# Decoder step on one core: order of the sum product and of four adaLN groups in the first stage

### Which function is being tuned?

```python
shift, scale, gate = jnp.split(c @ ada_w[i] + ada_b[i], 3, axis=-1)
h = rmsnorm(x, norm_pre[i]) * (1.0 + scale[:, None, :]) + shift[:, None, :]
...
xx = jnp.concatenate([h_prev[:, None, :].astype(h.dtype), h[:, :-1]], axis=1) - h
xm = h[:, :, None, :] + xx[:, :, None, :] * mu
proj = jnp.einsum('btmd,mde->btme', xm[:, :, :4], w_in)
r, k, v, g = proj[:, :, 0], proj[:, :, 1], proj[:, :, 2], proj[:, :, 3]
xw, xa = xm[:, :, 4], xm[:, :, 5]
w_log = -jax.nn.softplus(-(w0 + jnp.tanh(xw @ w1) @ w2).astype(f32)) - 0.5
a = jax.nn.sigmoid((a0 + (xa @ a1) @ a2).astype(f32))
```

### What was edited?

The product of the sum of squares goes ahead of the first adaLN group, and VectorE normalises all eight tiles before it adds the bias of the first group. The third group is loaded into `arena` and the fourth into the second ring slot; their rows and columns go to banks of `bk` instead of `pj`. TensorE makes the third group's rows ahead of the LoRA product, turns them behind it, makes the fourth group's rows, and turns these behind the first half of projection 0. The waits follow from that.

```diff
--- before.py
+++ after.py
@@ -431,7 +431,9 @@
 
         NSTEP = TT * H
         FIRST = (0, 2, 1, 3)
-        adaw = [ring[:, 0, :], ring[:, 1, :]] + [XM[:, i, :, :].rearrange("p k n -> p (k n)")[:, 0:4096] for i in (0, 1)]
+        adaw = [ring[:, 0, :], ring[:, 1, :], arena[:, 4096:8192], ring[:, 1, :]]
+        ada_rows_at = [pj[:, 0, 0, :], pj[:, 0, 1, :], bk[:, 0, :], bk[:, 0, :]]
+        ada_cols_at = [pj[:, 1, 0, 0:36], pj[:, 1, 1, 0:36], bk[:, 1, 0:36], bk[:, 1, 64:100]]
         MIXED = ((4, 2), (5, 3), (0, 0), (1, 1), (3, 3), (2, 2))
 
         def mixed(mu, k):
@@ -479,6 +481,8 @@
                 if i == 2:
                     sp.dma_start(shin, d["shiftT"]).then_inc(s_l1, 16)
                     sp.dma_start(lora1, d["lora1"]).then_inc(s_l1, 16)
+                if i == 3:
+                    sp.wait_ge(s_ada_mm, 2)
                 sp.dma_start(adaw[i], d["ada"][g]).then_inc(s_ada[i], 16)
 
             def pair_weights(m):
@@ -496,9 +500,9 @@
                 src = d[name][g]
                 sp.dma_start(ring[:, SLOT[n], 0:src.shape[1]], src).then_inc(s_w[SLOT[n]], 16)
 
-            for m in range(2):
-                sp.wait_ge(s_ada_mm, 1 + m)
-                pair_weights(m)
+            pair_weights(0)
+            sp.wait_ge(s_ada_mm, ADA_FIRST)
+            pair_weights(1)
             for m in range(PAIRS):
                 if m == PAIRS - 1:
                     load(0)
@@ -580,17 +584,17 @@
                 act.wait_ge(s_ada_mm, i + 1)
                 if i >= 2:
                     act.wait_ge(s_adt, i - 1)
-                mark(A(arow[i % 2], pj[:, 0, i % 2, :], ACT.Identity), s_adr)
+                mark(A(arow[i % 2], ada_rows_at[i], ACT.Identity), s_adr)
 
             def first_inputs(i):
                 act.wait_ge(s_a0, i + 1)
                 for k in range(4 * i, 4 * i + 4):
                     mark(A(R1[:, k, 0:T], R1[:, k, 0:T], ACT.Identity, scale=A0[:, k, 0:1], bias=mod[:, M_SH0 + k, 0:1]), s_ha)
 
-            first_ada_rows(0)
             act.wait_ge(s_ms, 1)
             then(A(stat, stat, ACT.Ln))
             mark(A(stat, stat, ACT.Exp, scale=-0.5), s_rstd)
+            first_ada_rows(0)
             first_ada_rows(1)
             first_inputs(0)
             first_ada_rows(2)
@@ -977,29 +981,29 @@
 
             def first_ada(i):
                 pe.wait_ge(s_ada[i], 16)
-                if i >= 2:
-                    pe.wait_ge(s_adr, i - 1)
-                else:
-                    pe.wait_ge(s_bz, 1)
+                if i == 2:
+                    pe.wait_ge(s_ms, 1)
+                if i == 3:
+                    pe.wait_ge(s_adr, 3)
                 w = adaw[i].rearrange("p (k e) -> p k e", k=KT)
-                ada_half(pj[:, 0, i % 2, :], w, 0)
-                ada_half(pj[:, 0, i % 2, :], w, 1).then_inc(s_ada_mm, 1)
+                ada_half(ada_rows_at[i], w, 0)
+                ada_half(ada_rows_at[i], w, 1).then_inc(s_ada_mm, 1)
 
             def first_ada_turn(i):
                 pe.wait_ge(s_adr, i + 1)
-                if i >= 2:
-                    pe.wait_ge(s_ada_out, i - 1)
-                ada_columns(pj[:, 1, i % 2, :], arow[i % 2]).then_inc(s_adt, 1)
-
-            first_ada(0)
+                if i == 3:
+                    pe.wait_ge(s_ada_out, 3)
+                ada_columns(ada_cols_at[i], arow[i % 2]).then_inc(s_adt, 1)
+
+            pe.wait_ge(s_bz, 2)
             pe.wait_ge(s_sq, 3)
             for a in range(2):
                 last = mm(bk[:, a, 0:HALF], ones[:, :], R2[:, 0, a * HALF:(a + 1) * HALF], start=True, stop=True)
             last.then_inc(s_ss, 1)
-            first_ada_turn(0)
-            for i in range(1, ADA_FIRST):
+            for i in range(2):
                 first_ada(i)
                 first_ada_turn(i)
+            first_ada(2)
 
             def lora_hidden(half):
 
@@ -1024,9 +1028,14 @@
                         if m >= 1:
                             pe.wait_ge(s_ra, 7 * m - 1)
                         else:
-                            pe.wait_ge(s_ada_out, ADA_FIRST)
-                    if e == 1 and m >= 1:
-                        pe.wait_ge(s_ra, 7 * m)
+                            pe.wait_ge(s_adr, 2)
+                    if e == 1:
+                        if m >= 1:
+                            pe.wait_ge(s_ra, 7 * m)
+                        else:
+                            pe.wait_ge(s_ada_out, 2)
+                    if e == 3 and m == 0:
+                        pe.wait_ge(s_ada_out, ADA_FIRST)
                     if e == 2:
                         pe.wait_ge(s_rd, 3 * m + 1)
                     if e == 3 and m >= 1:
@@ -1291,8 +1300,13 @@
             pe.wait_ge(s_mask, 96)
             for half in range(2):
                 lora_hidden(half)
-                for e in (0, 1):
-                    project(0, e, 4 * half, 4 * half + 4)
+                if half == 0:
+                    first_ada_turn(2)
+                    first_ada(3)
+                project(0, 0, 4 * half, 4 * half + 4)
+                if half == 0:
+                    first_ada_turn(3)
+                project(0, 1, 4 * half, 4 * half + 4)
                 if half:
                     lora(0)
                 project(0, 3, 4 * half, 4 * half + 4)
@@ -1853,7 +1867,8 @@
         def _(dve):
             then, mark = counter(dve, s_dve)
             V = nc.vector
-            then(V.memset(pj[:, :, :, :], 0.0), s_bz)
+            mark(V.memset(pj[:, :, :, :], 0.0), s_bz)
+            then(V.memset(bk[:, 0, :], 0.0), s_bz)
             dve.wait_ge(s_const, 96)
 
             def add_tiles(a, b, n):
@@ -1870,7 +1885,7 @@
                 g = FIRST[i]
                 dve.wait_ge(s_adt, i + 1)
                 mark(V.tensor_tensor(mod[:, ADA_MT * g:ADA_MT * (g + 1), :],
-                                     pj[:, 1, i % 2, 0:36].rearrange("p (t n) -> p t n", n=9),
+                                     ada_cols_at[i].rearrange("p (t n) -> p t n", n=9),
                                      adab[:, ADA_MT * g:ADA_MT * (g + 1)].unsqueeze(2).to_broadcast([P, ADA_MT, 9]),
                                      ALU.add), s_ada_out)
 
@@ -1907,21 +1922,20 @@
                     mark(V.scalar_tensor_tensor(XM[:, dst, k, :], R2[:, k, :], vecs[:, V_MU + mu, k:k + 1],
                                                 R1[:, k, :], ALU.mult, ALU.add), s_xm)
 
-            first_ada(0)
             dve.wait_ge(s_ss, 1)
             then(V.tensor_scalar(two(stat), bk[:, 0:2, 0:HALF], 1.0 / D, EPS, ALU.mult, ALU.add), s_ms)
             dve.wait_ge(s_rstd, 1)
             normed(0)
+            normed(1)
+            first_ada(0)
             first_ada(1)
             modulated(0)
-            normed(1)
             differences(0)
             for i in range(2):
                 for n, (mu, dst) in enumerate(MIXED):
-                    if n == 2 and i == 0:
-                        dve.wait_ge(s_ada_mm, ADA_FIRST)
+                    if n == 3 and i == 0:
+                        first_ada(2)
                     if n == 4 and i == 0:
-                        first_ada(2)
                         first_ada(3)
                         modulated(1)
                     if n == 4 and i == 1:
```

### Where does the old version spend its time?

How to read it: one execution, slowest core, us unless ns; L and a number is a source line. 1 busy time by engine, 2 the same in 40 slices (tenths; PEclk the granted TensorE clock), 3 DMA queues, 4 the chain that set the end, 5 groups by cost and what they waited for, 6 DMA issues and landing times.

```text
span 1051.8 us, 23991 instructions
## 1 busy us (share of the span) xinstructions
PE 984.9 (94%) x10507; PEld 707.7 (67%) x10507; DVE 522.1 (50%) x1008; ACT 354.5 (34%) x732; POOL 88.4 (8%) x146
## 2 busy tenths in 40 slices
PE   3889999999999999999898999999899999999996
PEld 1467767776776777777554678887665777766566
DVE  3985455554645555464674544674103545443106
ACT  2232333234233332423311344433222454443102
POOL 0011010111101001110100120000010001000101
PEclk9698999999999999999999999999998999999989
DMA  8602040220404022040352743026252024324002
GB/s 351 272 2 81 2 152 15 84 83 3 165 2 164 4 85 82 13 155 2 118 214 82 284 177 145 0 83 271 94 168 56 39 102 158 145 106 156 1 1 82
DMA packets 20136, 110.33 MB, mean 105 GB/s; under 512 B 7224, under 2 KB 11968, under 8 KB 13888
## 3 DMA queue, kind: packets, MB, share of 16 engines
q1 hardware_dynamic: 14144, 85.18, 21.6%
q0 software_dynamic: 2304, 20.97, 5.4%
q10 hardware_dynamic: 3584, 2.65, 0.8%
HBM read 102.27 MB, written 5.19 MB: 102 GB/s over the span
## 4 chain that ended last, share of the span: by engine, by line
PE 85%; DVE 5%; DMA 3%; ACT 3%; issue 2%; SPq 1%; ACTq 0%; DVEq 0%
PE pj L1040 22%; PE pj L1506 7%; PE pj L1427 6%; PE pj L1592 3%; PE pj L1278 3%; PE pj L1657 3%; PE bk L969 2%; PE bk L1644 2%; DMA XM<-in_ada 2%; PE bk L1572 2%; PE pj L1447 2%; PE bk L1161 2%; PE bk L1151 2%; PE pj L1676 2%; PE bk L1628 2%
## 5 line engine op out<-in xcount | busy, mean ns | idle before, releaser
L1040 PE MATMUL pj<-XM,ring 128*128 128x260 f32 x992 | 256.3, 399 | 2.8 <-DVE R L1955 2.0
L1040 PEld LDWEIGHTS pj<-XM,ring 128*128 128x128 f32 x992 | 178.8, 191 | 41.9 <-issue 11.1
L1506 PE MATMUL pj<-R,ring 128*128 128x256 f32 (+1 forms) x352 | 78.3, 384 | 0.0
L1506 PEld LDWEIGHTS pj<-R,ring 128*128 128x128 f32 x352 | 66.6, 190 | 10.9 <-issue 0.9
L679 ACT ACTIVATE arena<-ring 64x256 f32<-64x256 f32 x80 | 33.2, 415 | 79.1 <-DVE ring L2009 77.8
L2017 DVE TENSOR_TENSOR arena<-arena,bk 128x512 f32<-128x512 f32 x40 | 27.5, 688 | 63.2 <-PE bk L1161 63.1
L1988 DVE TENSOR_TENSOR ring<-bk,arena 128x512 f32<-128x512 f32 x32 | 22.1, 689 | 36.7 <-PE bk L1106 36.2
L910 ACT ACTIVATE arena<-bk,arena 128x128 f32<-128x128 f32 (+3 forms) x32 | 16.9, 528 | 52.4 <-DVE arena L2303 52.4
L2012 DVE TENSOR_TENSOR arena<-bk,arena 128x512 f32<-128x512 f32 x40 | 27.4, 685 | 13.7 <-PE bk L1151 13.7
L1278 PE MATMUL pj<-R,ring 128*128 128x512 f32 x64 | 32.7, 623 | 1.6 <-DMA ring<-in_w_out 1.6
L1427 PE MATMUL pj<-XM,R 128*128 128x384 f32 (+1 forms) x128 | 33.6, 424 | 0.0
(11 more groups left out here) (367 smaller groups left out, 1814.2 us busy)
## 6 DMA issues: line engine op xcount, KB each, us to landing
ring<-in_ada SPq DMA_DIRECT2D x10, 2048.0 KB, 8.3
ring<-in_w_in SPq DMA_DIRECT2D x8, 2048.0 KB, 7.3
XM<-in_ada SPq DMA_DIRECT2D x6, 2048.0 KB, 14.0
ring<-in_b_w_in SPq DMA_DIRECT2D x3, 2048.0 KB, 7.8
ring<-in_w_out SPq DMA_DIRECT2D x2, 2048.0 KB, 8.2
R<-in_xT SPq DMA_DIRECT2D x2, 1040.0 KB, 6.0
R<-in_xT SPq DMA_DIRECT2D x1, 2080.0 KB, 12.4
XM<-in_Sd SPq DMA_DIRECT2D x1, 2048.0 KB, 18.6
```

What stands on the lines that cost most here:

```text
L1040: last = mm(out, w[:, e, k, :], XM[:, e, k, a * HALF:(a + 1) * HALF], start=(k == 0), stop=(k == KT - 1))
L1506: last = mm(pj[:, v // 2 % 2, v % 2, 0:c.stop - c.start], w[:, k, e * P:(e + 1) * P], H1[:, k, c], start=(k == 0), stop=(k == KT - 1))
```

### What were the times without the change?

| | |
|---|---|
| median of 3 runs | 1052.84 us (1052.14 to 1054.67) |
| profiled execution | 1053.58 us, span 1051.8 us, mean granted clock 0.974 |
| TensorE (PE) busy | 984.9 us, 94% of the span |
| VectorE (DVE) busy | 522.1 us, 50% |
| ScalarE (ACT) busy | 354.5 us, 34% |
| chain that ended last | PE 85%, DVE 5%, DMA 3%, ACT 3%, issue 2% |

### What was expected?

TensorE, at 94% of the span, was taken as the bound, with first-stage waits between it and VectorE. A batch 2 to 4.6 us later and 1.5 us of clock were summed as likeliest +4, giving 1056.8 us, range 1053.0 to 1060.5.

### Faster or slower?

Run time went up by 0.59%.

The changed kernel took 1058.47 us (median of five, 1057.96 to 1060.69) against 1052.84 us for the kernel before: 1.0059 times as long, 95% interval 1.0040 to 1.0077. It is slower by 5.6 us.

The account below looks back on a forecast made before the run.

Parts of the forecast that it names:

- the lead of the early normalisation: First stage: mixing starts about 2 us earlier than 33.14, the LoRA product at about 34.3 instead of 40.71; not kept.
- the longer chain: Before VectorE's second batch: LoRA product 5.2 us, third turn 1 to 1.9, fourth product 1.8 to 3.6, half projection 3.6, turn 1.
- the place of the fourth turn: VectorE needs the fourth group before its second batch; its turn, behind half a projection, ends at 47 to 49.6 us.
- TensorE would wait about 5 us: Ahead of the second LoRA product TensorE waits about 5 us instead of 1.06.
- the clock's term: The second LoRA product may run at the half clock: 5.2 instead of 3.73 us, 1.5 more.
- the first two modulation groups would still end near 26.5 us: First stage: the first two modulation groups still end near 26.5 us, mixing then starting at about 31.
- the second batch would come at 48.1 to 50.7 us: VectorE's second batch of mixed inputs starts 2 to 4.6 us later than before, after 1.1 us of modulation.
- nothing later pays it back: After the first stage nothing removed recovers the loss; no byte and no product goes away.
- The sum of +4 us: Whole kernel: later batch and slower product together add +2 to +6 us, likeliest +4; slower given 0.58.

### Why was the prediction right about the loss, and short in its size?

The main cause: the change puts the fourth adaLN group's product and turn behind the first LoRA product, with half a projection between them, on the way to VectorE's second batch of mixed inputs. The batch started at 50.55 us instead of 46.06, TensorE then waited 5.72 us instead of 1.06 ahead of the second LoRA product, and ran it in 6.40 us instead of 3.73, its clock granted at 0.50. That is 4.49 + 2.67 = 7.16 us at the projection behind it, in profiled executions whose spans differ by 7.1 us; the medians differ by 5.6 us (1058.47 against 1052.84, ratio 1.0059).

- That the lead of the early normalisation is lost again in the longer chain: right. The first LoRA product started 4.32 us earlier, and the batch came 8.81 us later relative to it (14.16 against 5.35 us). With only the groups moved and the sum product where it had been, the kernel took 1060.91 us (1.0067); with only the sum product moved, 1050.83 us (0.9987, interval 0.9970 to 1.0004). The harm is in the moved groups.
- That the place of the fourth turn matters: shown. With that turn ahead of the half projection the kernel took 1055.75 us, the ratio falling from 1.0059 to 1.0023: the wait ahead of the second LoRA product was 2.21 us and the product took 3.73 us.
- That TensorE would wait about 5 us and might lose its clock there: right (5.72 us), and the clock's term was too small. It was put at 1.5 us (5.2 against 3.73) by the first LoRA product of the kernel before, which ran at the half clock only in part (0.50 in 40 to 43 us, 0.87 in 43 to 46); it measured 2.67 us (6.40). With 12 products of zeros added in the wait, the batch as late as in the changed kernel (50.89 us), the product ran in 3.73 us, the kernel took 1055.15 us and the ratio was 1.0031. So the clock is a good third to a half of the loss: 2.67 of 7.16 us in the trace, 0.28 of 0.59 points in the times.
- That the first two modulation groups would still end near 26.5 us, the mixing start at 31 and the first LoRA product at 34.3: 1.8 and 2.1 us too early for the last two. In the changed kernel's profile the sum product was TensorE's first work and took 2.07 us, against 1.22 behind the first group in the kernel before, and the first group's product behind it took 3.60 us; the modulation ended at 28.46, the mixing began at 32.80 and the LoRA product at 36.39. In four of the five other traces with the sum product first, the first group's product took 2.40 to 2.57 us and the mixing did begin at 30.95 to 31.47 us. But in the three of them that keep the early LoRA product, it started at 36.72 to 37.43 us, because it waited for the last mask constant to land. The prediction had no term for that load, and no trace shows the LoRA product at 34.3.
- That the second batch would come at 48.1 to 50.7 us: it came at 50.55, inside the forecast, but two errors offset each other, which is luck. The chain started 2.1 us late, and it took 14.16 us, near the shorter end of the 13.7 to 16.4 us it was given, because the fourth product and the turns ran at their short ends (1.83, 0.99 and 0.81 us), with the granted clock back at 1.00 in 42 to 46 us.
- That nothing later pays it back: not contradicted. Behind the stage one pair of half projections took 7.28 us against 8.97 in the profile before, 1.69 us, by the clock granted there. But that pair took 7.28 us in five of the six other traces, also in the kernel before with only the sum product moved. So the 1.69 us belongs to the one profile of the kernel before and is not shown to come from the change.
- The sum of +4 us was short of the measured 5.6, by the clock's term and by the batch at the end of its range. With the terms as the traces have them the sum is 7.16 us, outside its +2 to +6; that the medians differ by less is in part luck.

What stays open: with the fourth turn ahead of the half projection the kernel still takes 0.23% more than before (0.13 to 0.34%). The trace has its second batch at 49.92 us, still 3.86 us late, behind a first LoRA product that started at 37.43 and took 6.72 us, mostly at the half clock. The fourth group's product and turn still stand between that product and the batch, 12.49 us from its start against 5.35 in the kernel before, so the same mechanism may be all that is left; no run puts them back ahead of the LoRA product with the new buffers kept. Moving the wait for the mask constants away from that product as well gave 1.0022, no measurable gain. A cost of the new buffers and banks of themselves is not excluded below that size, and no run tested it alone.

### What carries over to other kernels?

Before a piece of work is moved behind another on a busy engine, find who else waits for its result: here VectorE's batch stood behind every product that was put ahead of the fourth turn. A slot between products that looks free costs time when another engine needs what comes after it: the half projection of 3.71 us put ahead of the turn held the batch back by about 2.7 us (8.49 us from the end of the LoRA product to the batch, against 5.77 with the turn first). And count a wait of the matrix engine twice where it is long enough to lower the granted clock: once as idle time, once in the products that follow (here 5.72 us of waiting, and 2.67 us in the next product). Look also at what else gates a product that is moved earlier: here it was the load of a small constant.

### What did the runs show of the hardware that was not expected?

The same second LoRA product behind waits of the same length, 2.21 us, ran in 3.73 us in one kernel and in 5.42 us in another (granted clock in 58 to 62 us 1.00 and 0.73); behind waits of 1.06 and 1.74 us it took 3.73 us, and behind waits of 5.71 and 5.72 us 6.39 and 6.40 us. The Trainium skill ("TensorE: Matmul & The Clock Gate", section "What you observe") says that the point at which the clock rises in sustained work differs from run to run. Here it is the fall that differs, and the two kernels differ as well, so these runs do not show whether it is the same spread.

The last mask constant, 32 KB, which the first LoRA product needs too, landed 15.4 us after its issue in the changed kernel's profile, ahead of the product's other inputs, and 23.8 us after it with the fourth turn moved ahead, where the product started at 37.43 us although its mixed input had been ready near 34.4. Of the eight profiles two show 15.4 us and six 22.6 to 24.6 us; in the kernel before it was 24.4 us. Moving a product earlier brought a load into view that nobody had waited for at 40.71 us.
